# Summing adaLN's later vectors across partitions: short matmul after block transposes instead of a matmul for every block

### What is the reference?

```python
c_act = jax.nn.silu(c)
mod = (c_act @ w_ada[l] + b_ada[l])[:, None, :]      # 1024 -> 6 * 1024
shift1, scale1, gate1, shift2, scale2, gate2 = jnp.split(mod, 6, axis=-1)
h = rmsnorm(x, g_norm_mix[l]) * (1.0 + scale1) + shift1
proj = h @ w_in[l]                                   # q, k, v, conv inputs, gates
...                                                  # dilated attention, short convolution, merge
x = x + gate1 * (merged @ w_out[l])
h2 = rmsnorm(x, g_norm_mlp[l]) * (1.0 + scale2) + shift2
x = x + gate2 * (jnp.square(jax.nn.relu(h2 @ w_mlp_in[l])) @ w_mlp_out[l])
```

### What was edited?

When a third is accumulated, VectorE transposes `accm` in blocks of 32x32 and sums each row of a block, which leaves 128x64 partial sums. That is a function of its own in the list (`add_up`). In the next one, a single fp32 matmul with `sel` adds the four groups of 32 partitions and gives every group the totals. A gate is then 32x32 numbers: the bias is added, the block is transposed back and stored as a single row of 1024, and `Tail` reads that row broadcast to 128 partitions. Shift and scale columns are four small additions. The list has 20 functions instead of 18; the load that followed the last piece of a third comes after the row sums.

```diff
+    def blocks(self, out, in_):
+        return self.P.add('dve', lambda E: E.transpose(out=out, in_=in_), reads=[in_], writes=[out])
...
+    B.dma('sp', C['bgr'][0:64], io['bgr'])
...
-    B.memset('dve', ones32, 1.0)
+    B.memset('dve', onesc, 1.0)
+    B.tt('dve', sel[:, 0:32], id32[:, 0:32], id32[:, 32:64], ALU.add)
+    for q in (2, 3):
+        B.tt('dve', sel[:, 0:32], sel[:, 0:32], id32[:, q * 32:q * 32 + 32], ALU.add)
+    for q in (1, 2, 3):
+        B.cp('dve', sel[:, q * 32:q * 32 + 32], sel[:, 0:32])
...
-    def gate_bias(v, col0):
-        m0 = 16 if v == 0 else 40
-        for k in range(8):
-            blk = accm[:, col0 + k * 128:col0 + (k + 1) * 128]
-            B.stt('dve', blk, idb, C['bcol'][:, m0 + k:m0 + k + 1], blk, ALU.mult, ALU.add)
-
-    def gate_rows(v, col0, bank):
-        for half in range(2):
-            seg = accm[:, col0 + half * 512:col0 + (half + 1) * 512]
-            b = bank()
-            B.mm(B.psf(b), ones32, seg, True, True)
-            B.act(seg, B.psf(b), AF.Copy)
-            B.dma('sp', io['gbd'][v][:, half * 512:(half + 1) * 512], seg, wk=[('gbd', v, half)])
-
-    def sums(col0, bank):
+    def totals(spare):
+        B.blocks(spare, accm)
+        part = accm[:, 0:64]
+        P.add('dve', lambda E: E.tensor_reduce(out=part, in_=spare.rearrange('p (b t) -> p b t', t=32),
+                                               axis=mybir.AxisListType.X, op=ALU.add), reads=[spare], writes=[part])
+
+    def stacked(bank):
         b = bank()
-        for k in range(8):
-            B.mm(B.psf(b)[:, k:k + 1], accm[:, col0 + k * 128:col0 + (k + 1) * 128], onesc, True, True)
-        return B.psf(b)[:, 0:8]
+        B.mm(B.psf(b)[:, 0:64], sel, accm[:, 0:64], True, True)
+        return B.psf(b)
+
+    def gate_row(v, tot):
+        ps = slice(32 * v, 32 * v + 32)
+        g, gt = accm[ps, 64:96], accm[ps, 96:128]
+        B.tt('dve', g, tot[ps, 32 * v:32 * v + 32], C['bgr'][ps], ALU.add)
+        B.blocks(gt, g)
+        B.dma('sp', io['gbd'][v].rearrange('o (b d) -> (o b) d', b=32), gt, wk=[('gbd', v)])
+
+    def cols(dst, tot, c0, bias):
+        for q in range(4):
+            ps = slice(32 * q, 32 * q + 32)
+            B.tt('dve', dst[ps], tot[ps, c0 + q:c0 + 32:4], bias[ps], ALU.add)
...
         def piece(bank):
             ada(p, k)
-            if q + 3 < 16:
-                ada_load(1 + (q + 3) // 8, (q + 3) % 8)
-            if k == 7:
-                gate_bias(p - 1, 0 if p == 1 else 1024)
+            if q != 7:
+                ada_next(q)
         return piece
 
+    def add_up(q):
+        def up(bank):
+            totals(ring[(8 + q) % len(ring)])
+            ada_next(q)
+        return up
+
     def end_1(bank):
-        gate_rows(0, 0, bank)
-        B.tt('dve', modc[:, 24:32], sums(1024, bank), C['bcol'][:, 24:32], ALU.add)
+        tot = stacked(bank)
+        gate_row(0, tot)
+        cols(modc[:, 24:32], tot, 32, C['bcol'][:, 24:32])
...
-    late += [late_piece(q) for q in range(8)] + [end_1] + [late_piece(q) for q in range(8, 16)] + [end_2]
+    late += [late_piece(q) for q in range(8)] + [add_up(7), end_1]
+    late += [late_piece(q) for q in range(8, 16)] + [add_up(15), end_2]
...
-        B.dma('sp', self.g1b, io['gbd'][0], rk=[('gbd', 0, 0), ('gbd', 0, 1)])
+        B.dma('sp', self.g1b, io['gbd'][0].partition_broadcast(128), rk=[('gbd', 0)])
```

More of the change, by code:

```diff
@@ L297, in front @@
     P = B.P
-    hT, idb, ones32, modc, onesc = C['hT'], C['idb'], C['ones32'], C['modc'], C['ones32'][:, 0:1]
+    hT, idb, sel, modc, onesc = C['hT'], C['idb'], C['sel'], C['modc'], C['onesc']
     ring = [B.f32(68.5 + 8 * i, 2048) for i in range(3)]
@@ L414, in front, with ada_next @@
         B.ts('dve', hT[:, 0, k, :], hT[:, 0, k, :], modc[:, k:k + 1], modc[:, 8 + k:9 + k], ALU.mult, ALU.add)
-    def gate_bias(v, col0):
-        m0 = 16 if v == 0 else 40
-        for k in range(8):
-            blk = accm[:, col0 + k * 128:col0 + (k + 1) * 128]
-            B.stt('dve', blk, idb, C['bcol'][:, m0 + k:m0 + k + 1], blk, ALU.mult, ALU.add)
-    def gate_rows(v, col0, bank):
-        for half in range(2):
-            seg = accm[:, col0 + half * 512:col0 + (half + 1) * 512]
-            b = bank()
-            B.mm(B.psf(b), ones32, seg, True, True)
-            B.act(seg, B.psf(b), AF.Copy)
-            B.dma('sp', io['gbd'][v][:, half * 512:(half + 1) * 512], seg, wk=[('gbd', v, half)])
-    def sums(col0, bank):
-        b = bank()
-        for k in range(8):
-            B.mm(B.psf(b)[:, k:k + 1], accm[:, col0 + k * 128:col0 + (k + 1) * 128], onesc, True, True)
-        return B.psf(b)[:, 0:8]
+    def totals(spare):
[4 more added lines that the diff above has]
+    def stacked(bank):
+        b = bank()
+        B.mm(B.psf(b)[:, 0:64], sel, accm[:, 0:64], True, True)
[10 more added lines that the diff above has]
+            B.tt('dve', dst[ps], tot[ps, c0 + q:c0 + 32:4], bias[ps], ALU.add)
+    def ada_next(q):
+        q += 3
+        if q < 16:
+            ada_load(1 + q // 8, q % 8)
     def late_piece(q):
@@ L441, in piece @@
             ada(p, k)
-            if q + 3 < 16:
-                ada_load(1 + (q + 3) // 8, (q + 3) % 8)
-            if k == 7:
-                gate_bias(p - 1, 0 if p == 1 else 1024)
-        return piece
+            if q != 7:
+                ada_next(q)
+        return piece
+    def add_up(q):
[3 more added lines that the diff above has]
+        return up
     def end_1(bank):
-        gate_rows(0, 0, bank)
-        B.tt('dve', modc[:, 24:32], sums(1024, bank), C['bcol'][:, 24:32], ALU.add)
+        tot = stacked(bank)
+        gate_row(0, tot)
+        cols(modc[:, 24:32], tot, 32, C['bcol'][:, 24:32])
     def end_2(bank):
-        gate_rows(1, 1024, bank)
-        B.tt('dve', modc[:, 16:24], sums(0, bank), C['bcol'][:, 32:40], ALU.add)
+        tot = stacked(bank)
+        gate_row(1, tot)
+        cols(modc[:, 16:24], tot, 0, C['bcol'][:, 32:40])
         B.stt('dve', modc[:, 16:24], modc[:, 16:24], 1.0, C['gcol'][:, 8:16], ALU.add, ALU.mult)
     late = C['late']
-    late += [late_piece(q) for q in range(8)] + [end_1] + [late_piece(q) for q in range(8, 16)] + [end_2]
+    late += [late_piece(q) for q in range(8)] + [add_up(7), end_1]
+    late += [late_piece(q) for q in range(8, 16)] + [add_up(15), end_2]
     def value(t, g, i):
@@ L1028, in run @@
             self.load_w2(j)
-        B.dma('sp', self.g2b, io['gbd'][1], rk=[('gbd', 1, 0), ('gbd', 1, 1)])
+        B.dma('sp', self.g2b, io['gbd'][1].partition_broadcast(128), rk=[('gbd', 1)])
         B.dma('sp', self.gfb, io['gvec'][0:1, :].partition_broadcast(128))
@@ L1051, in build_program @@
                         ('w1', [8, 128, 8, 512]), ('w2', [8, 128, 4, D]), ('abias', [N_HEADS, 128, 512]),
-                        ('ident', [128, 128])):
+                        ('ident', [128, 128]), ('bgr', [64, 32])):
         io[name] = B.din(name, shape)
     io['out'] = B.nc.dram_tensor('out', [S, D], F32, kind='ExternalOutput').ap()
-    for name, shape, dt in (('x1s', [S, D], F32), ('gbd', [2, 128, D], F32), ('w2b', [8, 128, 4, D], BF16), ('vd', [12, 128, 32, 128], BF16), ('hTd', [8, 128, 8, 512], BF16),
+    for name, shape, dt in (('x1s', [S, D], F32), ('gbd', [2, 1, D], F32), ('w2b', [8, 128, 4, D], BF16), ('vd', [12, 128, 32, 128], BF16), ('hTd', [8, 128, 8, 512], BF16),
                             ('h2d', [8, 128, 8, 512], BF16), ('wcb', [8, 128, 8, 3, 128], BF16),
@@ L1062, in build_program @@
     C['onesb'] = B.bf16(0.25, 128)
-    C['ones32'] = B.f32(0.5, 128)
+    C['sel'] = B.f32(0.5, 128)
     C['modc'] = B.f32(1, 32)
@@ L1074, in build_program @@
     C['gcol'] = B.f32(4.1875, 24)
+    C['bgr'] = B.f32(4.3125, 32)
+    C['onesc'] = B.f32(4.4375, 1)
     C['oT'] = B.bf16(68.5, 4 * S).rearrange('p (j t) -> p j t', j=4)
@@ L1153, in make_in_maps @@
         'abias': _alibi_bias_table(),
+        'bgr': f(f(inputs['b_ada'][0]).reshape(6, 32, 32)[[2, 5]].transpose(0, 2, 1)).reshape(64, 32),
         'ident': np.eye(128, dtype=np.float32),
```

### Where does the old version spend its time?

The page is one execution under the profiler, slowest core; times in us unless marked ns, Lnnn a source line. Parts: engine busy times, 40 slices in busy tenths (PEclk is TensorE's granted clock), DMA queues, the critical chain, the costliest instruction groups (busy, mean ns, idle before and its releaser), DMA issues.

```text
span 2425.9 us, 37652 instructions; the slowest of 8 cores (2415.7 to 2425.9 us)
## 1 busy us (share of the span) xinstructions
PE 2383.4 (98%) x12212; PEld 1168.3 (48%) x12212; DVE 1083.3 (45%) x1570; ACT 809.6 (33%) x1389; POOL 305.2 (13%) x506
## 2 busy tenths in 40 slices
PE   6899999999999999999999999999999999999998
PEld 5455555555554444444444444444444444444444
DVE  3234377667583635445353444533243333334343
ACT  2455446565653223131322313413131212212131
POOL 0000123232253121111212111000000000000000
PEclk9999999999999999999999999999999999999999
DMA  8777554445436565665655556931102020101101
GB/s 253 202 258 239 159 126 108 109 89 115 125 125 196 202 199 199 205 202 194 206 199 179 202 179 212 234 131 53 52 36 87 1 87 18 70 36 53 44 27 53
DMA packets 76030, 331.30 MB, mean 137 GB/s; under 512 B 8640, under 2 KB 22080, under 8 KB 65600
## 3 DMA queue, kind: packets, MB, share of 16 engines
q1 hardware_dynamic: 70800, 286.94, 34.1%
q0 software_dynamic: 5040, 41.95, 9.8%
HBM read 308.93 MB, written 83.89 MB: 162 GB/s over the span
## 4 chain that ended last, share of the span: by engine, by line
PE 93%; DMA 3%; ACT 1%; DVE 1%; issue 1%; SPq 0%; DVEq 0%; ACTq 0%
PE ps L243 92%; DMA vd<-big 1%; ACT big L264 1%; PE ps L247 1%; DVE big L272 1%; DMA big<-wgb 0%; DMA big<-x 0%; DMA big<-wa 0%; DVE big L281 0%; DVE big L267 0%; SPq L287 0%; DVE big L277 0%; DVEq L174 0%; ACT L264 0%; DVE big L361 0%
## 5 line engine op out<-in xcount | busy, mean ns | idle before, releaser
L243 PE MATMUL ps<-big 128*128 128x512 bf16 (+3 forms) x11700 | 2354.9, 363 | 13.2 <-DVE big L281 6.0
L243 PEld LDWEIGHTS ps<-big 128*128 128x128 bf16 (+1 forms) x11700 | 1135.1, 102 | 1218.6 <-issue 29.0
L267 DVE TENSOR_TENSOR big<-ps,big 128x512 f32<-128x512 f32 (+3 forms) x963 | 682.8, 725 | 977.4 <-PE ps L243 528.9
L264 ACT ACTIVATE big<-ps 128x512 f32<-128x512 f32 (+2 forms) x612 | 358.6, 595 | 658.4 <-PE ps L243 463.1
L264 ACT ACTIVATE big<-big 128x512 bf16<-128x512 f32 (+6 forms) x412 | 268.1, 656 | 720.4 <-DVE big L267 625.4
L267 POOL TENSOR_TENSOR big<-big 128x256 bf16<-128x256 bf16 (+2 forms) x273 | 219.6, 806 | 1734.5 <-ACT big L264 1232.8
L264 ACT ACTIVATE big<-ps,big 128x512 f32<-128x512 f32 (+1 forms) x248 | 169.1, 736 | 227.8 <-PE ps L243 194.4
L277 DVE SCALAR_TENSOR_TENSOR big<-big 128x512 f32<-128x512 f32 (+4 forms) x192 | 180.4, 945 | 72.0 <-POOL big L272 50.0
L267 DVE TENSOR_TENSOR big<-big 128x512 f32<-128x512 f32 (+3 forms) x163 | 113.5, 696 | 22.8 <-ACT big L264 6.1
L281 DVE CAST big<-ps 128x512 bf16<-128x512 f32 x76 | 51.8, 688 | 124.1 <-PE ps L243 114.3
L272 DVE TENSOR_SCALAR big<-big 128x1024 bf16<-128x1024 f32 (+5 forms) x125 | 58.3, 504 | 107.6 <-ACT big L264 88.6
(11 more groups left out here) (12 smaller groups left out, 13.4 us busy)
## 6 DMA issues: line engine op xcount, KB each, us to landing
big<-wgb SPq DMA_DIRECT2D x64, 896.0 KB, 6.1
big<-wcb SPq DMA_DIRECT2D x64, 768.0 KB, 4.5
big<-x SPq DMA_DIRECT2D x64, 512.0 KB, 5.8
big<-wa SPq DMA_DIRECT2D x16, 1024.0 KB, 6.8
x1s<-big SPq DMA_DIRECT2D x32, 512.0 KB, 2.9
big<-x1s SPq DMA_DIRECT2D x32, 512.0 KB, 3.2
out<-big SPq DMA_DIRECT2D x31, 512.0 KB, 2.6
big<-vd SPq DMA_DIRECT2D x11, 1024.0 KB, 12.3
```

What stands on the lines that cost most here:

```text
L243: return self.P.add('pe', lambda E: E.matmul(out, lhsT=lhsT, rhs=rhs, start=start, stop=stop), reads=[lhsT, rhs], writes=[out])
L264: return self.P.add('act', lambda E: E.activation(out=out, in_=in_, func=func, **kw), reads=rd, writes=wr)
L267: return self.P.add(eng, lambda E: E.tensor_tensor(out=out, in0=a, in1=b, op=op), reads=[a, b], writes=[out])
```

### What were the times without the change?

| what | value |
|---|---|
| time, median of 3 | 2428.91 us (2428.37 to 2430.41) |
| profiled execution, its own time | 2427.41 us |
| its span, slowest core | 2425.9 us |
| TensorE busy | 2383.4 us (98%) |
| VectorE busy | 1083.3 us (45%) |
| ScalarE busy | 809.6 us (33%) |
| GpSimd busy | 305.2 us (13%) |
| the chain that ended last | PE 93%, DMA 3%, ACT 1%, DVE 1%, issue 1% |

### What was expected?

The prediction took TensorE to bound the kernel around the change: 2428.9 us, less 6.1 us of fp32 matmul work, plus 1.0 us of further waiting, gave 2423.8 us, range 2420.5 to 2428.5 us.

### Did it help?

The kernel needs nearly the same time, 0.28% less.

The kernel takes 2421.95 us in the median of 10 runs against 2428.64 us before, measured beside it. Some executions of every kernel fall into a slower state of the chip; the medians include them, the ratios leave them out. The ratio of after to before is 0.9972, 95% interval 0.9962 to 0.9983, so about 6.8 us less (4.1 to 9.2 us).

What follows compares the result with a forecast made beforehand.

Steps and rivals of the forecast that it cites:

- TensorE as the bound: Projections and attention loop around both end steps: TensorE is never idle, so fp32 passes there cost time, 3.42 us per step.
- the size of the gain: Both end steps: about 6.84 us of TensorE work removed, some 0.7 us put back, 6.1 us off the bounding engine.
- the two short matmuls: Put back on TensorE: two fp32 matmuls of two passes each, 0.17 us per pass, some 0.7 us in all.
- The new burst: VectorE's transpose and row sums: about 4.7 us, as long as the 4.65 us burst they replace.
- The way to the slower side: Transpose and sums take twice as long, TensorE waits some 8 us, kernel ends at 2431 us; slower by over 0.2%: 0.08.
- The further waits: Third head: VectorE, busy 9.24 of 11.00 us, catches up more slowly after the second burst; 1 us of further waiting allowed.
- the first burst: VectorE's burst in the projections: has a bank rotation ahead of it and should cost nothing.
- The sum: Whole kernel: 2428.9 - 6.1 + 1.0 = 2423.8 us, just at the edge of 0.2%.
- the two further slots: Late work takes two slots more, moving the second burst and seven small operations from the second head into the third.

### Why was the prediction right?

**The main cause.** The fp32 matmuls that summed each late third over the partitions ran on TensorE, which was never idle in the stretches around them, so their time was added to the total. Replacing them by a single short one in the kernel before, and leaving all else, shortened the part from the second projection tile to the end of attention by 6.0 us; the whole change shortened it by 5.4 us (5.5 us when counted from TensorE's own start on that tile). With only the gates' wide stores narrowed, it stayed within 0.2 us.

**TensorE as the bound, and the size of the gain.** The prediction read 3.42 us per end step from two stretches of equal projection work, one with the twenty fp32 passes and one without, and set 0.7 us against it for the two short matmuls: 6.1 us. The removal alone gave 6.0 us. This step held, but one term in it was too large: in the kernel with the passes taken out, the stretch that holds a short matmul took 17.81 us against 17.64 us without one, so the two short matmuls cost some 0.34 us together and not 0.7 us, although their busy time does read 0.7 us in the trace after.

**The new burst.** Transpose and row sums were put at 4.7 us, from an elementwise operation of the same width; they took 2.32 and 2.29 us. The Trainium skill ("VectorE: DVE Perf Modes", the perf-mode tier table) lists row reductions at VectorE's single rate whatever the type, and gives 2293 ns for another operation at that rate over 2048 fp32 elements; the row sums' 2.29 us agree. The way to the slower side, a transpose at twice the price, did not come about.

**The further waits.** One microsecond was allowed, all of it at the second burst, because that burst moves to the busier third head. About one was found, but in two places, and the total agrees partly by luck: at the burst TensorE waited 1.14 and 0.41 us where it had waited 1.03 us, so 0.5 us more; and in the projections a transpose of the tile that used to follow the first end step now waits 0.45 us for the normalised rows, a wait that the tiles ahead of it have before and after the change, and that the fp32 passes had covered (with the passes alone taken out of the kernel before, it is there too, at 0.34 us):

```profile
245.42 0.39 PE L247 MATMUL ps<-big 128*128 128x128 bf16 x3
246.26 0.44 PE L247 MATMUL ps<-big 128*128 128x128 bf16 x5 [0.45 <-DVE big L276]
```

That is TensorE's timeline after; the first burst itself, right behind those rows, made TensorE wait for nothing.

**The sum.** Minus 6.1 plus 1.0 gave 5.1 us less. The traces show 5.4 to 5.5 us less in the part that the change touches, and their terms add up to it: two times 3.42 us less, 0.34 us for the short matmuls, and 0.45 and 0.52 us of new waits make 5.5 us less. The measured 2421.95 us lies 1.9 us under the forecast of 2423.8 us. The interval of the ratio (4.1 to 9.2 us) holds both 5.1 and 5.4 us; what the whole time gained beyond 5.5 us is not shown to belong to the change. In the profiled executions the slowest core reached the second projection tile 1.7 us earlier than before, but at that point the cores of one execution differ by 8 to 10 us. The forecast lay almost on the boundary of 0.2% (4.9 us), and the chances (faster by more 0.50, within it 0.42) said so. The ratio puts the gain at 0.28%, but its interval, 0.17 to 0.38%, reaches just below the boundary, so the measurement leaves the side itself not quite settled.

**What the prediction did not see.** The extra step for the burst is the part that protects the gain. With the row sums in the same step as the last weighted sum, and so back in the second head, VectorE is away for 6.9 us in one piece; TensorE then waited 3.5 us, its granted clock fell from 1.00 to 0.50, and 3.8 of the 5.4 us were lost again. The prediction counted the two further slots only as a cost, because they push the burst into a busier head. No run moved the burst within the third head or to the fourth, so whether the remaining 0.5 us can be had is open.

### What carries over to other kernels?

Where one engine bounds a stretch, a few small operations on it can be priced by laying two equal stretches side by side, one with and one without them; here that gave 6.1 us where removal gave 6.0. Moving them to an engine with room pays most when the new work comes in short pieces: bursts of 4.6 us cost 1.0 to 1.6 us of waiting here, one of 6.9 us cost 3.5 us and then the clock. Splitting the burst over two steps was worth 3.8 us here; making it smaller was not tried.

### What did the runs show of the hardware?

- A wait of 3.5 us lowered TensorE's granted clock from 1.00 to 0.50 on all eight cores, that is from 2.4 to 1.2 GHz; on the slowest core it came back some 5 us after the work resumed. The Trainium skill ("TensorE: Matmul & The Clock Gate", What's actually happening) describes the lower clock as the default that activity releases, and names 1.2 and 2.4 GHz as its two states. The trace agrees: stretches of 2 us on that core show 1.00 before the wait and 0.50 after it, and values between, as 0.87 and 0.92, only where the clock changes. After the waits of 1.14 and 0.41 us in the kernel after, the clock stayed at 1.00 on all cores from 340 to 385 us.
- The waits of 1.13, 0.41 and 0.79 us around the fp32 passes that were put back into the kernel after were followed by a fall to 0.50 on three of eight cores, which cost them 1.6 to 3.3 us against the others. The other five show the same waits and no fall; what decides which cores are hit was not settled.
- Two fp32 passes of 128x64 lengthened a full stretch of TensorE by 0.17 us, where twenty fp32 passes (two matmuls of 128x512 and eight of 128x1, two passes each) lengthened it by 3.42 us.
- VectorE took 2.32 us to transpose 128x2048 fp32 in blocks of 32x32, and 2.29 us to sum its rows of 32.
